# First mixture: the first chunk of each tile in three ring slots of its own

### What is the reference?

```python
def moe_swiglu(u, w_router, wg, wu, wd):
    ...
    logits = (xf @ w_router).astype(F32)
    vals, idx = lax.top_k(logits, TOP_K_EXPERTS)
    w = jax.nn.softmax(vals, axis=-1)
    gate = jnp.sum(jax.nn.one_hot(idx, N_EXPERTS, dtype=F32) * w[..., None], axis=1)
    y = jnp.zeros_like(xf)
    for e in range(N_EXPERTS):
        y = y + gate[:, e:e + 1].astype(xf.dtype) * swiglu(xf, wg[e], wu[e], wd[e])
    return y.reshape(bsz, seq, d)
```

### What does the change do?

The first chunk (0) of every tile gets three slots of its own, the other six chunks share the other three. Chunk 0 of the next tile is issued between the granules of chunk 2 of this tile; at a tile's end the granules of chunk 1 of the next tile are issued where chunk 0's were. Before the mixture, chunk 0 and chunk 1 of the first tile are loaded, and `win2.0` and `win2.1` are loaded behind the last tile's granules. TensorE's code for a chunk is now a function, called once ahead of the loop over chunks 1 to 6 and once inside it; some semaphores are created only for the mixture that uses them.

```diff
         BEFORE_MOE1 = len(stream)
+        mix[0].first_slots = [next_slot() for _ in range(3)]
         mix[0].slots = [next_slot() for _ in range(3)]
         HELD = next_slot()
...
                 def tile(q, W):
                     pe.wait_ge(M.xgA, q + 1)
                     pe.wait_ge(M.xgV, q + 1)
                     pe.matmul(psum[:, 1, 511:512], zeros[:], zeros[:, 0:1], start=True, stop=True, skip_group_check=True)
-                    with pe.Fori(0, CH) as c:
-                        n = q * CH + c
...
+                    chunk(q * CH, W, M.first_slots, M.first_land, q * 16 + 16, q + 1)
+                    with pe.Fori(1, CH) as c:
+                        chunk(q * CH + c, W, M.slots, M.land, (q * (CH - 1) + c) * 16)
...
             M = mix[0]
             CH = M.CH
-            for i in range(6):
-                if i % 2 == 0:
-                    sp.wait_ge(*freed[occupant[M.slots[i // 2]]])
-                granule(0, 0, i)
-            for n in names[BEFORE_MOE1:AFTER_MOE1]:
-                load(n)
+            for c, slots, landed_in in ((0, M.first_slots, M.first_land), (1, M.slots, M.land)):
+                for i in range(6):
+                    if i % 2 == 0:
+                        sp.wait_ge(*freed[occupant[slots[i // 2]]])
+                    granule(0, c, i, slots, landed_in)
             sp.wait_ge(s_tab, 1)
             last = sp.value_load(M.tab[0:1, TABLE:TABLE + 1], min_val=0, max_val=TABLE - 2)
             with sp.Fori(0, last) as q:
                 e = sp.value_load(M.tab[0:1, bass.ds(q, 1)], min_val=0, max_val=E1 - 1)
-                for c in range(CH - 1):
+                following = sp.value_load(M.tab[0:1, bass.ds(q + 1, 1)], min_val=0, max_val=E1 - 1)
+                for c in range(1, CH - 1):
                     for i in range(6):
                         sp.wait_ge(*granule_used(q, c, i))
-                        granule(e, c + 1, i)
-                e = sp.value_load(M.tab[0:1, bass.ds(q + 1, 1)], min_val=0, max_val=E1 - 1)
+                        granule(e, c + 1, i, M.slots, M.land)
+                        if c == 1:
+                            granule(following, 0, i, M.first_slots, M.first_land)
                 for i in range(6):
                     sp.wait_ge(*granule_used(q, CH - 1, i))
-                    granule(e, 0, i)
+                    granule(following, 1, i, M.slots, M.land)
             e = sp.value_load(M.tab[0:1, bass.ds(last, 1)], min_val=0, max_val=E1 - 1)
-            for c in range(CH - 1):
+            for c in range(1, CH - 1):
                 for i in range(6):
                     sp.wait_ge(*granule_used(last, c, i))
-                    granule(e, c + 1, i)
+                    granule(e, c + 1, i, M.slots, M.land)
...
+            for n in names[BEFORE_MOE1:AFTER_MOE1]:
+                load(n)
             for n in names[AFTER_MOE1:]:
                 load(n)
```

More of the change, by code:

```diff
@@ L218, in __init__ @@
                 self.land = [sem(f"{tag}_landed{i}") for i in range(nland)]
+                self.first_slots = []
+                self.first_land = [sem(f"{tag}_first_landed{i}") for i in range(6)] if N != HD else []
                 self.tab = tab
@@ L226, in __init__ @@
                 self.selG = prob[:, 0, :]
[L227 to L231, removed]
+                self.tr = sem(f"{tag}_transposed")
+                if N == HD:
+                    self.gB, self.uB = sem(f"{tag}_odd_gates_done"), sem(f"{tag}_odd_ups_done")
+                    self.ht, self.odd = sem(f"{tag}_hidden_turned"), sem(f"{tag}_odd_slot_free")
+                else:
+                    self.ua = sem(f"{tag}_ups_of_three_done")
+                    self.clA, self.clV = sem(f"{tag}_cleared_low"), sem(f"{tag}_cleared_high")
+                    self.ytA, self.ytV = sem(f"{tag}_sums_low"), sem(f"{tag}_sums_high")
         mix = [Mix("m1", E1, F1, 96, 6, posi[:, 0:64], 80), Mix("m2", E2, F2, 64, 6, posi[:, 64:64 + 4 * TABLE + 3], 0)]
@@ L796, in first_mixture @@
                 N, CH = M.N, M.CH
-                wg, wu = (slot_view(M.slots[r], KT, 512) for r in range(2))
-                wd = slot_view(M.slots[2], 4, D)
                 def block(out, w, x, c0, **kw):
@@ L806, in first_mixture, with chunk @@
                 pe.wait_ge(s_tab, 1)
+                def chunk(n, W, slots, land, count, cleared=None):
+                    wg, wu, wd = (slot_view(x, *d) for x, d in zip(slots, ((KT, 512), (KT, 512), (4, D))))
+                    for k in range(KT):
+                        if k % 4 == 0:
+                            pe.wait_ge(land[k // 4], count)
+                        for f in range(4):
+                            mm = block(lambda r: psum[r:r + HD, 0, N * f:N * f + W], wg[:, k, :], M.xg[:, k, 0:W], P * f,
+                                       start=(k == 0 and f == 0), stop=(k == KT - 1))
+                        if k % 4 == 3:
+                            mm.then_inc(M.g, 1)
+                    for k in range(KT):
+                        if k % 4 == 0:
+                            pe.wait_ge(land[2 + k // 4], count)
+                        for f in range(3):
+                            mm = block(lambda r: psum[r:r + HD, 1, N * f:N * f + W], wu[:, k, :], M.xg[:, k, 0:W], P * f,
+                                       start=(k == 0 and f == 0), stop=(k == KT - 1))
+                    mm.then_inc(M.ua, 1)
+                    pe.wait_ge(M.sg, n + 1)
+                    for k in range(KT):
+                        mm = block(lambda r: psum[r:r + HD, 0, 4 * N:4 * N + W], wu[:, k, :], M.xg[:, k, 0:W], P * 3,
+                                   start=(k == 0), stop=(k == KT - 1))
+                        if k % 4 == 3:
+                            mm.then_inc(M.u, 1)
+                    if cleared is not None:
+                        pe.wait_ge(M.clA, cleared)
+                        pe.wait_ge(M.clV, cleared)
+                    for f in range(4):
+                        if f in (0, 3):
+                            pe.wait_ge(M.hid, n * 2 + (1 if f == 0 else 2))
+                        if f % 2 == 0:
+                            pe.wait_ge(land[4 + f // 2], count)
+                        for k in range(KT):
+                            mm = block(lambda r: psum[r:r + HD, 2 + k // 4, N * (k % 4):N * (k % 4) + W], wd[:, f, :],
+                                       M.hidden[:, 0, N * f:N * f + W], P * k, start=False, stop=False)
+                        if f % 2:
+                            mm.then_inc(M.dn, 1)
                 def tile(q, W):
@@ L2606, in _, with granule @@
             WEIGHTS = ("moe_w_gate", "moe_w_up", "moe_w_down")
-            def granule(e, c, i):
-                M = mix[0]
+            def granule(e, c, i, slots, land):
                 r, j = i // 2, i % 2
                 w = A[WEIGHTS[r]][bass.ds(e, 1)][:, c, :, SLOT // 2 * j:SLOT // 2 * j + SLOT // 2]
-                dst = ring[:, M.slots[r], SLOT // 2 * j:SLOT // 2 * j + SLOT // 2]
-                sp.dma_start(dst, w.rearrange("e p n -> p (e n)")).then_inc(M.land[i], 16)
+                dst = ring[:, slots[r], SLOT // 2 * j:SLOT // 2 * j + SLOT // 2]
+                sp.dma_start(dst, w.rearrange("e p n -> p (e n)")).then_inc(land[i], 16)
             def granule_used(q, c, i):
@@ L2632, in _ @@
                 e = sp.value_load(M.tab[0:1, bass.ds(q, 1)], min_val=0, max_val=E1 - 1)
-                for c in range(CH - 1):
+                following = sp.value_load(M.tab[0:1, bass.ds(q + 1, 1)], min_val=0, max_val=E1 - 1)
+                for c in range(1, CH - 1):
                     for i in range(6):
                         sp.wait_ge(*granule_used(q, c, i))
-                        granule(e, c + 1, i)
-                e = sp.value_load(M.tab[0:1, bass.ds(q + 1, 1)], min_val=0, max_val=E1 - 1)
+                        granule(e, c + 1, i, M.slots, M.land)
+                        if c == 1:
+                            granule(following, 0, i, M.first_slots, M.first_land)
                 for i in range(6):
                     sp.wait_ge(*granule_used(q, CH - 1, i))
-                    granule(e, 0, i)
+                    granule(following, 1, i, M.slots, M.land)
             e = sp.value_load(M.tab[0:1, bass.ds(last, 1)], min_val=0, max_val=E1 - 1)
-            for c in range(CH - 1):
+            for c in range(1, CH - 1):
                 for i in range(6):
                     sp.wait_ge(*granule_used(last, c, i))
-                    granule(e, c + 1, i)
+                    granule(e, c + 1, i, M.slots, M.land)
             for r in range(3):
+                occupant[M.first_slots[r]] = f"start{r}"
+                freed[f"start{r}"] = granule_used(last, 0, 2 * r + 1)
                 occupant[M.slots[r]] = f"first{r}"
                 freed[f"first{r}"] = granule_used(last, CH - 1, 2 * r + 1)
+            for n in names[BEFORE_MOE1:AFTER_MOE1]:
+                load(n)
             for n in names[AFTER_MOE1:]:
```

### What did one profiled run look like?

The page is one execution under the profiler, slowest core; times in us unless marked ns, Lnnn a source line. Parts: engine busy times, 40 slices in busy tenths (PEclk is TensorE's granted clock), DMA queues, the critical chain, the costliest instruction groups (busy, mean ns, idle before and its releaser), DMA issues.

```text
span 2027.6 us, 71150 instructions
## 1 busy us (share of the span) xinstructions
PE 1904.2 (94%) x32806; PEld 1681.0 (83%) x32807; DVE 577.5 (28%) x1346; ACT 440.5 (22%) x873; POOL 42.3 (2%) x73
## 2 busy tenths in 40 slices
PE   7979999999999999999999999999999999678898
PEld 4868888878658999999999999999998878557676
DVE  2877733342552301010010101010102353611122
ACT  3351000043563211111010111111112332311112
POOL 0000000000011000000000000000000000100010
PEclk8989999999899999999999999999999999898899
DMA  9717878734564798989999999999997212187995
GB/s 396 275 45 304 353 310 327 294 133 170 205 269 176 312 395 338 396 346 390 422 391 422 395 422 401 422 390 422 395 422 316 83 42 95 59 339 300 430 427 237
DMA packets 68332, 621.66 MB, mean 307 GB/s; under 512 B 7584, under 2 KB 7840, under 8 KB 8480
## 3 DMA queue, kind: packets, MB, share of 16 engines
q1 hardware_dynamic: 62496, 541.65, 66.2%
q0 software_dynamic: 5184, 75.50, 8.9%
q10 hardware_dynamic: 576, 3.42, 0.4%
HBM read 619.50 MB, written 1.05 MB: 306 GB/s over the span
## 4 chain that ended last, share of the span: by engine, by line
PE 73%; DMA 19%; DVE 4%; ACT 2%; issue 1%; POOLq 0%; DVEq 0%; SPq 0%; POOL 0%; ACTq 0%
PE psum L803 26%; DMA ring<-in_moe_w_up 14%; PE psum L574 10%; DMA ring<-in_w_up 4%; PE psum L673 4%; PE psum L690 4%; PE psum L699 4%; PE psum L881 4%; PE psum L789 2%; PE psum L939 2%; PE psum L528 1%; PE psum L1342 1%; PE psum L858 1%; PE psum L553 1%; PE psum L584 1%; PE psum L628 1%
## 5 line engine op out<-in xcount | busy, mean ns | idle before, releaser
L803 PE MATMUL psum<-uT,ring 128*64 128x80 f32 (+1 forms) x14336 | 546.2, 237 | 18.3 <-DMA ring<-in_moe_w_up 14.2
L803 PEld LDWEIGHTS psum<-uT,ring 128*64 128x64 f32 x14336 | 527.5, 137 | 33.1 <-DMA ring<-in_moe_w_up 22.9
L803 PE MATMUL psum<-arena,ring 128*64 128x80 f32 (+1 forms) x7168 | 269.7, 236 | 1.5 <-issue 1.4
L803 PEld LDWEIGHTS psum<-arena,ring 128*64 128x64 f32 x7168 | 264.0, 137 | 1.7 <-issue 1.7
L1991 DVE TENSOR_TENSOR arena<-arena,psum 128x288 f32<-128x288 f32 x56 | 25.4, 454 | 692.0 <-PE psum L803 692.0
L1550 ACT ACTIVATE arena<-psum 128x384 f32<-128x384 f32 x56 | 27.5, 492 | 664.7 <-PE psum L803 664.7
L881 PEld LDWEIGHTS psum<-ring,uT 128*32 128x32 f32 x3584 | 105.8, 116 | 37.7 <-DMA ring<-in_w_up 15.5
L881 PE MATMUL psum<-ring,uT 128*32 128x128 f32 x3584 | 111.9, 288 | 25.8 <-DMA ring<-in_w_up 13.3
L1817 DVE SCALAR_TENSOR_TENSOR arena<-ring,cact,arena 128x512 f32<-128x512 f32 x168 | 126.2, 751 | 5.7
L574 PE MATMUL psum<-uT,ring 128*128 128x256 f32 (+1 forms) x496 | 112.2, 388 | 1.8 <-ACT uT L1428 1.8
L574 PEld LDWEIGHTS psum<-uT,ring 128*128 128x128 f32 (+1 forms) x496 | 95.0, 193 | 17.7 <-issue 3.4
(11 more groups left out here) (495 smaller groups left out, 1768.0 us busy)
## 6 DMA issues: line engine op xcount, KB each, us to landing
ring<-in_moe_w_gate SPq DMA_DIRECT2D x112, 1024.0 KB, 10.4
ring<-in_moe_w_up SPq DMA_DIRECT2D x112, 1024.0 KB, 9.9
ring<-in_moe_w_down SPq DMA_DIRECT2D x112, 1024.0 KB, 11.4
ring<-in_w_ada.0 SPq DMA_DIRECT2D x12, 2048.0 KB, 17.2
ring<-in_w_ada.1 SPq DMA_DIRECT2D x12, 2048.0 KB, 14.4
ring<-in_w_ada SPq DMA_DIRECT2D x12, 2048.0 KB, 9.9
ring<-in_w_gate POOLq DMA_DIRECT2D x12, 2048.0 KB, 10.4
ring<-in_w_up POOLq DMA_DIRECT2D x12, 2048.0 KB, 11.9
```

The lines of the kernel that those rows point to most:

```text
L803: mm = pe.matmul(out(HD * hc), w[:, c0 + HD * hc:c0 + HD * hc + HD], x, skip_group_check=True, **kw)
```

### How fast was the old version?

| | before |
|---|---|
| time, median of 3 runs (lowest to highest) | 2036.22 us (2026.36 to 2036.97) |
| profiled execution: its time, its span | 2029.28 us, 2027.6 us |
| TensorE matmul busy | 1904.2 us (94%) |
| the matmul line of the first mixture (L803), 21504 matmuls, busy | 546.2 + 269.7 us |
| bytes moved by DMA, mean rate | 621.66 MB, 307 GB/s |
| moe_w_gate, moe_w_up, moe_w_down: issues of 1 MB, median to landing | 112 each; 10.4, 9.9, 11.4 us |

### What did the forecast say?

Weight transfers, not TensorE, were taken to bound the six 80-wide tiles. Five such tiles (+47), two 96-wide tiles (+2 to +3 each) and the last (-5) gave about +45 us on 2036: 2080 us, range 2052 to 2100.

### Faster or slower?

Run time went up by 6.0%.

The kernel after took 2154.99 us (median of 4 runs, 2147.36 to 2160.33), against 2034.8 us for the kernel before beside it: a ratio of 1.0596, 95% interval 1.0549 to 1.0643, slower by some 120 us. The forecast was slower, 2080 us. The profiled execution of after has a span of 2156.6 us, 129.0 more than before's 2027.6.

The account below looks back on a forecast made before the run.

Parts of the forecast that it names:

- The queue is thus empty for about 11.5 us a tile: At a narrow tile's start: the next weight request comes late, leaving the transfer queue empty about 11.5 us.
- The hole from the last request of one tile to the first of the next: Between tiles: the next request needs half the second chunk's gates, 8.3 + 13.35 + 2.2 = 23.9 us.
- some 2 us to restart: After the queue's empty stretch in a tile: some 2 us more for transfers to restart.
- The forecast tile of 118 us: An 80-wide tile of 107.8 us becomes about 118 us, 10 us more.
- at most 3.3 us could be had from earlier loading: In an 80-wide tile: 107.8 us holds 104.5 us of transfers, so earlier loading gains at most 3.3 us.
- The other side: Late chunks: the 11.8 us is one slot's round trip, so added slots help; about 2003 us, chance of faster 0.06.
- +47 for the five narrow tiles ahead of the last: Five 80-wide tiles, each about 10 us longer, together give about +47 us.
- +2 to +3 for each wide tile: The two 96-wide tiles, bound by TensorE at 111 us for seven chunks, lose 2 to 3 us each.
- -5 for the last: The last tile preloads nothing for a following tile and gains 5 us.
- twelve granules: After the restart in a tile, chunk 2 has twelve 1 MB granules (2.48 us each) before it.

### Why was the prediction right in its direction and wrong in its size?

A tile's seven chunks are numbered from 0. Tiles 0 and 1, of 96 columns, are the wide ones, tiles 2 to 7, of 80, the narrow ones; the pause is the 8.3 us of gather, transposes and scatter between two tiles; "code shifted" means twelve unused matmuls and a semaphore increment, 49 instructions, put in front of the loop over narrow tiles.

The main cause of the loss is twofold, and the two halves are of like size. Loading the next tile's first chunk between the granules of chunk 2 leaves the transfer queue empty at each tile's start: alone it cost 76 us (2109.3 against 2032.9 us, with the code shifted so that no fetch was needed). And a tile's code, doubled by the chunk written out ahead of the loop, is fetched anew in each of the last five tiles: alone it cost 72 us (2104.6 us, with slots and loads as before). Both together cost 120 us. With both taken out and all else of the change kept, the kernel took 2028.9 us against 2032.9.

- **"The queue is thus empty for about 11.5 us a tile", and a narrow tile, bound by its transfers, grows by as much: right.** The hole from the last request of one tile to the first of the next was predicted at 23.9 us and was 24.1 us with the code shifted; the transfer engines' share there was 0.20 over the 15.6 us behind the pause, 12.5 us of idle time. Over the 2.0 us behind the next request it was 0.55, another 0.9 us, so that the forecast of 11.5 us and some 2 us to restart is met in sum. The forecast tile of 118 us came out at 118.7 us on average there, against 107.7 before. In the kernel after, the transfer engines had a share of 0.02 for 18.2 us of a tile, where before the lowest stretch, of 13.3 us, had 0.86.
- **"at most 3.3 us could be had from earlier loading" in a tile: it held.** With the first chunk loaded behind chunk 6 and the code shifted, tiles 3 to 6 took 105.8 us, 1.9 less than before, at a transfer share of 1.01 (tile 4). Even then the time was the same within the interval (ratio 0.9985, 0.9967 to 1.0003).
- **The other side, "a round trip of one slot rather than full transfer engines", for 2003 us: it did not happen.** Some 11.8 us from release to landing (11.65 to 11.87) stand in the last two chunks of every narrow tile in all six kernels, with three slots or six.
- **The step that failed: the sum had no term for TensorE's code.** A chunk is 384 matmuls with 384 weight loads, the pause 90 of each (64 + 8 + 16 + 2 in the chain of waits): 768 + 180, some 950 instructions in a tile's loop before, and 2 x 768 + 180, some 1,716, after, semaphores and branches not counted. The diff shows the doubling; the prediction passed over it. In the kernel after, each of the last five tiles fetched 9 pieces of 16 KB, and TensorE stood some 6 us at its start. The matmuls behind that gap ran slowly too: the granted clock was 0.87 of full speed (between its two levels, 2.4 and 1.2 GHz) instead of 1.00, the first 256 took 11.41 us against 9.07 before, and the stretch up to the next request 18.2 us instead of 15.6. All this came in front of the next request for weights, which thus left 32.8 us behind the last one instead of 24.1, and the tile grew from 118.7 to 128.8 us. These 46 us (2155.0 against 2109.3) were outside the forecast altogether; but the load order alone, at 2109.3 us, also came out above the forecast 2080, for the sizes below.
- **The rule behind the refetch.** The Trainium skill, in "Runtime: NRT & Kernel Launch", section "Instruction fetch mechanics", says that TensorE's instruction memory holds 2048 instructions, refilled in order in blocks of 16 KiB or 256 instructions, and that a branch to a block which is not held stalls for its fetch. The trace agrees on the block length: with the code doubled alone TensorE stopped about every 127 matmul and load pairs, 254 instructions. The same section also calls the memory only two such blocks, 32 KiB, without naming an engine; for TensorE the trace does not bear that out, since 1,716 instructions repeated without a single fetch once they were shifted by 49. Nor do the 2048 instructions settle it alone: 1,716 are fewer, and yet were fetched anew before the shift. The refetch thus hangs on where the loop lies as well as on its length; the second wide tile, with as long a code in its own loop, had no gap either. Which places are free of it was not tried beyond this one shift.
- **The load order's own terms were mis-sized too.** The forecast was about +45 us: +47 for the five narrow tiles ahead of the last, +2 to +3 for each wide tile, -5 for the last. With the code shifted, the mixture took 72.7 us more than before (958.5 against 885.8): +57.0, +15.9 together, and -0.2. Tile 2 alone took 13.0 us of the 57.0, with the 2.57 us of the added matmuls in it. In a wide tile TensorE needs 15.9 us a chunk (111.03 / 7), more than the 14.9 us of a chunk's transfers, and makes nothing up, so that a wait for weights stays in the tile. The prediction let chunk 2 wait behind twelve granules; in the order of the diff chunk 2's own six alternate with those of the next tile's chunk 0, and it is chunk 3 that stands behind all twelve. In the first wide tile of the kernel after, chunk 3's gates were requested at 704.2 and landed at 724.2 us. With those loads moved alone, a wide tile took 111.03 us again. The last tile has one chunk less to load, 14.9 us; but with the code shifted its first request left 24.1 us behind its gather, against 10.8 before, which takes back 13.3 us of it: 106.7 us, before 106.9.
- **The two costs do not add: 76 + 72 against 120 us.** The price of the refetch depends on the loads beside it: 72 us with the loads of before, 63 us with the first chunk loaded behind chunk 6 (2092.1 against 2028.9), 46 us with the order of after. With the code doubled alone, TensorE stood in issue waits for 59.6 us of the mixture (29.4 at the tiles' start, 30.2 in the chunks); in the kernel after these come to 45.9 us (30.2 and 15.7). That the later fetches there find the queue empty or fall into a wait for weights is a likely reason, but was not tried by itself.

Some 10 of the 129 us between the two profiles lie behind the mixture. From 75 to 150 us behind its end the granted clock was 0.91 in the kernel after and 1.00 before; with the code doubled alone it was 0.95 there, with the code shifted alone 0.91, with both causes gone 1.00. What sets it was not tried.

### What carries over to other kernels?

Where one queue of transfers is the bound, ask of a new order of loads when each request can leave: here a buffer loaded much earlier than it was needed moved the idle time into the queue (2109.3 us), and the same buffer loaded just ahead of its use did not (2028.9 us, both without the refetch). When a loop body is written out a second time, count the instructions of the outer loop, not of the inner one, and look in the profile for packets of instructions in its later passes; here the fetch also held back what the engine would have released, the next request for weights (32.8 us behind the last one instead of 24.1).

### What had not been expected of the hardware

- A loop of some 1,716 instructions was refetched in every pass or in none, depending on 49 instructions in front of it: 9 packets of 16 KB a tile against 0, and 46 us of the whole kernel (2155.0 against 2109.3).
- The price of the same refetch went with the load on the transfer engines: the gap at a tile's start was 5.5 to 6.4 us at shares of 0.30 to 0.51 (ten gaps), and 8.1 to 8.6 us at shares of 1.00 to 1.02 (five gaps).
- A gap of 6 us in TensorE's work was followed by a lower granted clock (0.87 over the next 18.2 us, in tile 5 of the kernel after); the same work took 15.6 us at 1.00 where there was no gap.
